# Four modulation jobs placed among the first projection jobs of an eight-core hybrid block

## The chip, the cores and the metric

The kernel runs as one program on all 8 cores of one Trainium2 chip. Each core computes the 128 output tokens of its own block of the grid (8 rows by 16 columns), and repeats for itself what all cores need (the RG-LRU scan and the long convolution see all tokens). The metric is the device time of the slowest core in microseconds. Engines: PE is TensorE, DVE VectorE, ACT ScalarE, POOL GpSimd, SP SyncE, which only issues DMAs here.

## What is computed

One layer of a hybrid backbone (D = 1024, 1024 latent tokens, 256 context tokens). Cut to what matters here:

```python
def modulation(cond, w, b):                       # w: ada_w (1024, 6 * 1024)
    m = jax.nn.silu(cond) @ w + b
    return jnp.split(m, 6, axis=-1)

sh_m, sc_m, gt_m, sh_f, sc_f, gt_f = modulation(c, ada_w, ada_b)
csh_m, csc_m, ... = modulation(c_ctx, ada_w, ada_b)
h  = rmsnorm(x, g_mix_pre) * (1 + sc_m) + sh_m    # first two sixths: needed at once
hc = rmsnorm(ctx, g_mix_pre) * (1 + csc_m) + csh_m
y  = mixer(h, hc, ...)    # h @ w_in -> Hyena convolution | window attention | RG-LRU -> @ w_out
x  = x + gt_m * rmsnorm(y, g_mix_post)            # the other four sixths: needed only here
h  = rmsnorm(x, g_ffn_pre) * (1 + sc_f) + sh_f    # and in the feed-forward part
x  = x + gt_f * rmsnorm(swiglu(h, ffn_w_gu, ffn_w_down), g_ffn_post)
```

## The kernel before

Products run in single precision by parts: each operand is split into a high part (an fp32r copy, made by ACT) and a low part (operand minus high part, made by POOL or DVE), and three matmuls are added up: high times high, low times high, high times low.

The first two sixths of the modulation (4 chunks of 512 columns) are computed at the start, since the input needs them. The other four sixths, 4096 columns, are cut into 16 *late modulation jobs* of 256 columns (`MODS`, `MOD_W`). Each multiplies the two SiLU columns (in `silp`, 32 columns wide) by a 1024 x 256 block of `ada_w`: 8 matmuls in four column groups of the array (`mod_sum`). ACT copies the result to a row tile and issues a small DMA that puts its four rows into `lrows`; one last job (number 16) turns all rows into columns.

The projection `h @ w_in` is a list of *jobs* over 22 features of 128 columns (`FEATS`), and PE follows the list `ORDER`, which `schedule` writes out. Jobs 0 to 5 are the features r0 and r1 (RG-LRU input) in thirds of the tokens, jobs 6 to 13 the features h0 and h1 (Hyena) in halves. These 14 see all 1280 tokens. Ahead of jobs 3 and 4 PE turns the window input (`turn_window`); behind jobs 7 to 10 it runs the four gate products of the RG-LRU (`GATES_AFTER`). From job 14 on come the 16 *window features* (v, g, k, q, h2), over the core's 384 window tokens (`win`) and, for k and v, the 256 context tokens, with the steps of the FFT convolution between them (`BETWEEN`, `AFTER`) and the 16 late modulation jobs (`MODS_AFTER`): two at v1, two at v2, and so on down to two at k3.

Job j writes PSUM bank j % 2. It starts when that bank has been evicted (`lfree`) and the high part of its weights is there (`lhi`, by ACT in `lat_split`); its last third waits for the low part (`llo` by POOL in `lat_rest`, `llod` by DVE).

SP issues all weight loads in one fixed order. `lat_raw(fi)` loads the weights of feature fi (512 KB) into one of two slots, once the weights of feature fi - 2 are split. `mod_weights(n)` loads the two halves of late job n's weights (2 x 512 KB) into a ring of two, when job n - 2 is done.

The local window input has its own tiles: `xmw` (written by DVE in `window_modulate`, behind jobs 2 and 4), `hw_hi` (ACT, `window_heads`, four copies of 128x384 at jobs 3 and 5) and `hw_lo` (POOL, `window_rests`). They are first read by job 14. `hw_hi` lies at offset 65536, 12288 bytes per partition.

The RG-LRU goes round between engines behind jobs 7 to 11: PE gates, ACT tanh, exp and root (`lru_gates`, `lru_decay`), DVE `lru_input` and the scans. DVE then does, in a fixed order: `own_input`, `short_conv`, the last scan and join, `convolve(0)` (first stage, butterflies, product with the filter, inverse butterflies), `gate`, `convolve(1)`, then the parts of the attention. PE's inverse transform (`inverse`) waits for DVE by `v_ok`.

Of the kernel before, what the change touches and what calls it, by code (L numbers as in the profile page):

```python
# [26 lines left out]
D = 1024  # L27
SEQ = 1024
CTX = 256
KT = D // P  # L30
# [40 lines left out]
MODS = 16  # L71
MOD_W = 256
MOD = -1
THIRDS = ((0, 448), (448, 896), (896, ALL))
# [3 lines left out]
def schedule():  # L78

    out = []
    mods = iter(range(MODS))
    win = lambda fi, z: out.append(("job", (fi, "win", 0, z)))

    def mod(n):
        out.extend(("job", (MOD, "mod", m, m + 1)) for _, m in zip(range(n), mods))

    out += [("job", (fi, "all", *THIRDS[c])) for c in range(3) for fi in range(2)]  # L90
    out += [("job", (fi, "all", a, z)) for fi in range(2, len(SEQ_FEATS)) for a, z in HALVES]
    for feat in WIN_FEATS:
        fi = FEATS.index(feat)
        if feat[0] in WIN_COLS:
            win(fi, WIN_COLS[feat[0]])
            out += AFTER.get(feat, ())
            mod(MODS_AFTER.get(feat, 0))
            if feat == ("q", 2):
                out.append(("job", (MOD, "mod", MODS, MODS + 1)))
        else:  # L100
            win(fi, WIN)
            out += BETWEEN.get(feat, ())
            mod(MODS_AFTER.get(feat, 0) if feat != ("v", 0) else 0)
            out.append(("job", (fi, "all", 0, CTX)))
            out += AFTER.get(feat, ())
            mod(MODS_AFTER.get(feat, 0))
    return out
# [5 lines left out]
MODS_AFTER = {("v", 1): 1, ("v", 2): 1, ("h2", 0): 1, ("k", 0): 1, ("h2", 1): 1, ("k", 1): 1, ("q", 0): 1,  # L113
              ("k", 2): 1, ("q", 1): 1, ("k", 3): 1}
# [4 lines left out]
MOD_JOB = [j for j, job in enumerate(JOBS) if job[0] == MOD]  # L119
# [114 lines left out]
def program(nc, A, out):  # L234
    ctx = ExitStack()
    with ctx:
# [100 lines left out]
        lada = [[at(f"lada{r}{h}", H_ + 5120 * (4 + 2 * r + h) + 1024, [KT // 2, MOD_W]) for h in range(2)] for r in range(2)]  # L337
        larow = at("larow", H_ + 40960 + 5120 * 6 + 1024, [2, MOD_W])
# [37 lines left out]
        def small(name, shape):  # L376
# [84 lines left out]
            sem(n) for n in ("wp_hi", "wp_lo", "wp_lop", "na_hi", "h2_hi", "h2_lo")]  # L461

# [99 lines left out]
        def _(sp):  # L562
# [112 lines left out]
            for fi in range(2, len(SEQ_FEATS) + 3):  # L675
                lat_raw(fi)
# [3 lines left out]
            def mod_weights(n):  # L680

                if n >= 2:
                    sp.wait_ge(ljob, MOD_JOB[n - 2] + 1)
                c0 = 2 * D + n * MOD_W
                for h in range(2):
                    sp.dma_start(lada[n % 2][h][:], ada[:, 4 * h:4 * h + 4, c0:c0 + MOD_W]).then_inc(ada_ld[n % 2], 16)
# [7 lines left out]
            mod_weights(0)  # L694
            mod_weights(1)
# [59 lines left out]
        def _(act):  # L755
# [229 lines left out]

            def key_heads(hp):

                act.activation(kh[hp][:], kT[hp][:], ACT.Copy).then_inc(kh_ok, 1)

            j = -1  # L990
            for what, *args in ORDER:
# [40 lines left out]
                if j == 3:  # L1032
                    window_heads(0)
                if j == 5:
                    window_heads(1)
# [126 lines left out]
        def _(pool):  # L1162
# [55 lines left out]

            window_rests(0)
            lat_rest(2)  # L1220
# [21 lines left out]
            for fi in SPLIT[3:]:  # L1242
# [19 lines left out]
        def _(dve):  # L1262
# [291 lines left out]
            def short_conv(c):  # L1554

                dve.wait_ge(lfree[1], 4 + c)
                x, y = p_hy[:, c, :], conv[c // 2][:, c % 2, :]
# [334 lines left out]
        def _(pe):  # L1892
# [254 lines left out]
            def mod_sum(j):  # L2147
# [3 lines left out]
                if n < MODS:  # L2151
                    pe.wait_ge(ada_ld[n % 2], 16 + 32 * (n // 2 + 1))
# [8 lines left out]
                ins.then_inc(ljob, 1)  # L2161

# [7 lines left out]
            for what, *args in ORDER:  # L2170
# [8 lines left out]
                elif what == "job":  # L2179
# [5 lines left out]
                    else:  # L2185
                        lat_job(j)
                    if j in GATES_AFTER:
                        if j == 7:
                            pe.wait_ge(lw_ld, 256)
                        lru_gates(GATES_AFTER[j])  # L2190
# [188 lines left out]
```

## Time and profile before

| | us |
|---|---|
| runs | 511.54, 514.73, 524.26 |
| median | 514.73 |
| the profiled execution | 513.0 |
| span of its slowest core (core 5) | 511.2 |
| spans of its cores | 499.4 to 511.2 |
| DMA over the span of core 5 | 107.82 MB, mean 211 GB/s |
| PE busy, PE weight loads | 447.7, 354.8 |
| DVE, ACT, POOL busy | 398.9, 262.8, 155.6 |

The profile is of one execution on its slowest core, core 5; all times of the trace count from that core's first instruction. About 1.8 us of the execution's own time lie outside the span. The rough course: filter and input up to 128 us, jobs 0 to 13 up to 217, window features up to 351, attention to 390, feed-forward part to the end. A share of busy time is a mean over stages with different limits, so the stage has to be read by itself: who waits last for whom.

### The profile page before, as it was taken

To read this page: it belongs to the slowest core of one execution; us is meant where nothing else is said; L and a number is where in the kernel's file an instruction comes from. 1 tells how busy PE (TensorE), PEld (TensorE's weight loads), DVE (VectorE), ACT (ScalarE), POOL (GpSimd) and SP (SyncE) were. 2 spreads that over 40 slices of the span, in tenths; PEclk is the share of its full clock that TensorE was granted. 3 is DMA by queue.
4 is the path that set the end of the run, shared out by engine and by line. 5 is a ranking of instruction groups with operands and counts; after the bars stand their busy time and mean duration, and the time that the engine had idled before them with its cause. 6 is when DMAs were issued, how large, how long until landed. Compare 5 with 4: busy or idle time off the path is not lost.

```text
span 511.2 us, 6746 instructions; the slowest of 8 cores (499.4 to 511.2 us)
## 1 busy us (share of the span) xinstructions
PE 447.7 (88%) x2546; PEld 354.8 (69%) x2546; DVE 398.9 (78%) x539; ACT 262.8 (51%) x391; POOL 155.6 (30%) x90
## 2 busy tenths in 40 slices
PE   3488949999899999999949899889699399998994
PEld 0344547888798556898838788679577388877773
DVE  3799074888339589799998966997746869999996
ACT  2252596674422997723213113123588477776772
POOL 0067133756048030220100010005526044542641
PEclk9999969999899999999979899989989699999998
DMA  7999865654411111097997998966969989999941
GB/s 188 297 326 292 283 177 154 198 152 118 141 33 41 43 41 42 1 244 230 265 255 207 267 291 262 257 199 172 337 203 337 302 312 295 317 300 324 320 172 41
DMA packets 77323, 107.82 MB, mean 211 GB/s; under 512 B 4955, under 2 KB 51657, under 8 KB 77163
## 3 DMA queue, kind: packets, MB, share of 16 engines
q1 hardware_dynamic: 76035, 103.48, 67.3%
q10 hardware_dynamic: 1256, 3.91, 2.5%
q8 instruction: 20, 0.33, 0.2%
q14 instruction: 12, 0.10, 0.1%
HBM read 102.58 MB, written 4.73 MB: 210 GB/s over the span
## 4 chain that ended last, share of the span: by engine, by line
PE 53%; DVE 17%; DMA 16%; SPq 6%; issue 4%; ACT 3%; DVEq 0%; ACTq 0%
PE ps L2077 16%; DVE wb_lo L504 13%; PE ps L2080 7%; DMA raw<-in_ktab 5%; PE ps L2255 5%; DMA lada<-in_ada_w 4%; PE ps L2093 3%; SPq L577 3%; PE ps L2154 3%; PE ps L1935 3%; PE ps L2120 2%; DMA wb<-in_w_out 2%; PE ps L1948 2%; PE ps L2062 2%; PE ps L1955 2%
## 5 line engine op out<-in xcount | busy, mean ns | idle before, releaser
L504 DVE TENSOR_TENSOR wb_lo<-wb,wb_hi 128x1024 fp32r<-128x1024 f32 (+1 forms) x57 | 91.9, 1668 | 4.0 <-ACT wb_hi L1058 3.9
L504 POOL TENSOR_TENSOR wb_lo<-wb,wb_hi 128x1024 fp32r<-128x1024 f32 (+1 forms) x23 | 57.6, 2505 | 79.7 <-ACT wb_hi L1058 79.7
L1058 ACT ACTIVATE wb_hi<-wb 128x1024 fp32r<-128x1024 f32 (+1 forms) x80 | 73.0, 986 | 10.6 <-PE ps L2255 5.1
L2077 PE MATMUL ps<-ha_hi,w_hi 128*128 128x512 f32 (+3 forms) x176 | 62.5, 366 | 4.9 <-ACT kT L905 2.8
L1175 POOL TENSOR_TENSOR w_lo<-raw,w_hi 128x1024 fp32r<-128x1024 f32 x10 | 25.8, 2578 | 128.0 <-ACT w_hi L898 128.0
L2077 PE MATMUL ps<-ha_lo,w_hi 128*128 128x512 f32 (+3 forms) x176 | 61.0, 357 | 0.0
L2077 PEld LDWEIGHTS ps<-ha_hi,w_hi 128*128 128x128 f32 x176 | 35.6, 202 | 14.3 <-issue 4.9
L2077 PEld LDWEIGHTS ps<-ha_lo,w_hi 128*128 128x128 f32 x176 | 35.8, 204 | 3.0
L2255 PE MATMUL ps<-wb_hi,h2T_hi 128*128 128x512 f32 (+1 forms) x96 | 36.6, 387 | 0.0
L2255 PE MATMUL ps<-wb_hi,h2T_lo 128*128 128x512 f32 (+1 forms) x96 | 36.1, 382 | 0.0
L2080 PE MATMUL ps<-ha_hi,w_lo 128*128 128x512 f32 (+3 forms) x176 | 35.3, 343 | 0.0
L2080 PEld LDWEIGHTS ps<-ha_hi,w_lo 128*128 128x128 f32 x176 | 29.5, 192 | 3.0
L1573 DVE TENSOR_TENSOR fx<-fx 128x512 f32<-128x512 f32 x50 | 30.5, 684 | 0.3
L1182 POOL TENSOR_TENSOR w_lo<-raw,w_hi 128x1024 fp32r<-128x1024 f32 x8 | 19.1, 2390 | 36.9 <-ACT w_hi L800 36.9
L2154 PE MATMUL ps<-lada,silp 128*32 128x256 f32 x256 | 18.0, 400 | 9.7 <-DMA lada<-in_ada_w 9.7
L898 ACT ACTIVATE w_hi<-raw 128x1024 fp32r<-128x1024 f32 x14 | 14.7, 1053 | 20.4 <-DMA raw<-in_w_in 15.1
L2255 PE MATMUL ps<-wb_lo,h2T_hi 128*128 128x512 f32 (+1 forms) x96 | 22.8, 376 | 1.5 <-DVE wb_lo L504 1.4
L1426 DVE TENSOR_TENSOR kev<-ktmp,ps 128x512 f32<-128x512 f32 x8 | 5.5, 688 | 23.5 <-ACT ktmp L853 23.5
L1198 POOL TENSOR_TENSOR eo_lo<-eo,eo_hi 128x1024 fp32r<-128x1024 f32 x6 | 15.1, 2546 | 28.7 <-DVE kmax L1325 28.7
L2077 PE MATMUL ps<-hw_hi,w_hi 128*128 128x384 f32 x64 | 23.4, 366 | 0.0
L2077 PE MATMUL ps<-hw_lo,w_hi 128*128 128x384 f32 x64 | 22.4, 351 | 0.0
L2255 PEld LDWEIGHTS ps<-wb_hi,h2T_lo 128*128 128x128 f32 x96 | 18.6, 194 | 3.6 <-DVE h2T_lo L1860 0.4
(288 smaller groups left out, 1052.4 us busy)
## 6 DMA issues: line engine op xcount, KB each, us to landing
wb<-in_ffn_w_gu SPq DMA_DIRECT2D x10, 2048.0 KB, 14.2
lada<-in_ada_w SPq DMA_DIRECT2D x32, 512.0 KB, 8.7
raw<-in_w_in SPq DMA_DIRECT2D x22, 512.0 KB, 8.0
wb<-in_ffn_w_down SPq DMA_DIRECT2D x5, 2048.0 KB, 12.6
ada<-in_ada_w SPq DMA_DIRECT2D x4, 2048.0 KB, 23.0
raw<-in_ktab SPq DMA_DIRECT2D x8, 512.0 KB, 9.0
spec<-kev SPq DMA_DIRECT2D x32, 128.0 KB, 2.2
kf<-spec SPq DMA_DIRECT2D x16, 256.0 KB, 7.6
```

The source lines that it names most:

```text
L504: engine.tensor_tensor(piece(i, p, wb_lo), piece(i, p, wb), piece(i, p, wb_hi).bitcast(F32), ALU.subtract).then_inc(signal, 1)
L577: sp.dma_start(ada0[q][:], ada[:, :, q * HALF:(q + 1) * HALF]).then_inc(ada_ld[q], 16)
L1058: act.activation(piece(i, p, wb_hi), piece(i, p, wb), ACT.Copy).then_inc(wp_hi, 1)
L1175: pool.tensor_tensor(w_lo[:, b, :], raw[:, fi % 2, :], w_hi[:, b, :].bitcast(F32), ALU.subtract).then_inc(llo, 1)
L1182: pool.tensor_tensor(w_lo[:, n % 2, :], raw[:, n % 2, :], w_hi[:, n % 2, :].bitcast(F32), ALU.subtract).then_inc(klo, 1)
L1573: link.mark(dve.tensor_tensor(rows(out), rows(a), rows(b), op))
L1935: pe.matmul(bank(k), w_hi[:, x, k * P:(k + 1) * P], eo_hi[:, k, r, :], start=i < 2, stop=False)
L2077: pe.matmul(dst, w_hi[:, b, k * P:(k + 1) * P], x[:, k, a:z], start=k == 0 and n == 0, stop=False)
L2080: ins = pe.matmul(dst, w_lo[:, b, k * P:(k + 1) * P], hi[:, k, a:z], start=False, stop=k == KT - 1)
L2093: ins = pe.matmul(ps[ee, 2 + g * 3 + part, 0:w_], l_w[ee, g * 4 + d * 2 + c, :], l_u[c][ee, o0:o0 + w_], start=True, stop=True)
L2154: ins = pe.matmul(ps[32 * (k % 4):32 * (k % 4) + 32, j % 2, 0:MOD_W], silp[:, k, :], lada[n % 2][k // 4][:, k % 4, :], start=k < 4, stop=k ...
L2255: ins = pe.matmul(ps[:, banks[b], 0:width], left(k)[x], chunk(i, ring)[:, k, b * width:(b + 1) * width], start=first and k == lo == x == 0 ...
```

## The change

Late modulation jobs 0 to 3 leave the job list (the list's jobs start at number 4; v1 and k3 lose their two each). Their sums (`early_sum`) run on PE behind jobs 2, 3, 4 and 5, into PSUM banks 2 and 3. Their weights come in halves of 512 KB, eight *chunks*, through a ring of three slots, `early`, that lies where `hw_hi` lies. ACT copies each result (`early_out`) and issues its row DMA. Since `hw_hi` can't be written before the ring is done with, its copies move from jobs 3 and 5 to jobs 7 and 9, and POOL's `window_rests` move behind the low parts of features 2 to 4 and of feature 5. SP issues chunks 0 to 2 ahead of the loads of features 2 and 3, and the other five, each behind a wait for a sum, ahead of those of features 4 to 8.

```diff
+EARLY = 4
+EARLY_AFTER = {2: 0, 3: 1, 4: 2, 5: 3}
...
-    mods = iter(range(MODS))
+    mods = iter(range(EARLY, MODS))
...
-MODS_AFTER = {("v", 1): 1, ("v", 2): 1, ("h2", 0): 1, ("k", 0): 1, ("h2", 1): 1, ("k", 1): 1, ("q", 0): 1,
-              ("k", 2): 1, ("q", 1): 1, ("k", 3): 1}
+MODS_AFTER = {("v", 2): 1, ("h2", 0): 1, ("k", 0): 1, ("h2", 1): 1, ("k", 1): 1, ("q", 0): 1, ("k", 2): 1, ("q", 1): 1}
...
+        early = [at(f"early{r}", 65536 + 4096 * r, [KT // 2, MOD_W]) for r in range(3)]
+        erow = [at(f"erow{r}", a, [MOD_W]) for r, a in enumerate((64512, 105472))]
...
+        early_ld = (ada_ld[2], ada_ld[3], dec_ld)
...
-            for fi in range(2, len(SEQ_FEATS) + 3):
+            def early_weights(c):
+
+                if c >= 3:
+                    sp.wait_ge(ada_mm, 5 + (c - 3) // 2)
+                n, h = c // 2, c % 2
+                c0 = 2 * D + n * MOD_W
+                sp.dma_start(early[c % 3][:], ada[:, 4 * h:4 * h + 4, c0:c0 + MOD_W]).then_inc(early_ld[c % 3], 16)
+
+            for c in range(3):
+                early_weights(c)
+            lat_raw(2)
+            lat_raw(3)
+            for c in range(3, 2 * EARLY):
+                early_weights(c)
+            for fi in range(4, len(SEQ_FEATS) + 3):
                 lat_raw(fi)
...
-            mod_weights(0)
-            mod_weights(1)
+            mod_weights(EARLY)
+            mod_weights(EARLY + 1)
...
+            def early_out(n):
+
+                act.wait_ge(ada_mm, 5 + n)
+                if n >= 2:
+                    act.wait_ge(row_mv[n % 2], 16 * (n // 2))
+                act.activation(erow[n % 2][:], ps[:, 2 + n % 2, 0:MOD_W], ACT.Copy).then_inc(arow_ok, 1)
+                act.wait_ge(arow_ok, 5 + n)
+                act.dma_start(lrows[n:n + 97:32, :], erow[n % 2][0:97:32, :]).then_inc(row_mv[n % 2], 16)
...
-                if j == 3:
+                if j - 1 in EARLY_AFTER:
+                    early_out(EARLY_AFTER[j - 1])
+                if j == 7:
                     window_heads(0)
-                if j == 5:
+                if j == 9:
                     window_heads(1)
                 if j == 7:
                     lru_decay(0, 0)
...
+            for fi in (2, 3, 4):
+                lat_rest(fi)
             window_rests(0)
-            lat_rest(2)
+            lat_rest(5)
             window_rests(1)
...
-            for fi in SPLIT[3:]:
+            for fi in SPLIT[6:]:
...
             def short_conv(c):
 
                 dve.wait_ge(lfree[1], 4 + c)
+                if c == 2:
+                    for r in range(2):
+                        dve.wait_ge(row_mv[r], 8 * EARLY)
...
-                    pe.wait_ge(ada_ld[n % 2], 16 + 32 * (n // 2 + 1))
+                    pe.wait_ge(ada_ld[n % 2], 16 + 32 * ((n - EARLY) // 2 + 1))
...
+            def early_sum(n):
+
+                if n >= 2:
+                    pe.wait_ge(arow_ok, 3 + n)
+                for k in range(KT):
+                    c = 2 * n + k // 4
+                    pe.wait_ge(early_ld[c % 3], 16 * (c // 3 + 2))
+                    ins = pe.matmul(ps[32 * (k % 4):32 * (k % 4) + 32, 2 + n % 2, 0:MOD_W], silp[:, k, :], early[c % 3][:, k % 4, :],
+                                    start=k < 4, stop=k >= 4)
+                ins.then_inc(ada_mm, 1)
...
+                    if j in EARLY_AFTER:
+                        early_sum(EARLY_AFTER[j])
                     if j in GATES_AFTER:
                         if j == 7:
                             pe.wait_ge(lw_ld, 256)
+                            pe.wait_ge(arow_ok, 4 + EARLY)
                         lru_gates(GATES_AFTER[j])
```

## Rows read from the trace of the kernel before

**Rows 1.** Chain that ended last, 120 to 367 us: start, length, what.

```profile
132.31 5.08 PE ps L2077 x16
...
139.01 1.31 PE ps L2049 x12
140.32 3.25 PE ps L2077 x16
...
145.19 1.31 PE ps L2049 x12
...
150.69 2.77 PE ps L2077 x16
...
154.85 3.67 PE ps L2077 x16
...
239.36 1.00 PE ps L2154 x16
...
296.86 7.11 PE ps L2132 x32
...
349.15 2.07 PE ps L2062 x16
```

**Rows 2.** Waits of PE, 125 to 350 us: total, times, longest.

```profile
PE ps L2154 <- DMA lada<-in_ada_w: 9.7, 3, 6.4
PE ps L2077 <- ACT kT L905: 2.8, 1, 2.8
PE ps L2077 <- DVE p_xr L1475: 1.8, 1, 1.8
```

**Rows 3.** Busy time by stretch: length, PE, PEld, DVE, ACT, POOL, PEclk, DMA, GB/s.

```profile
132.00:136.00 4.00, 3.69 (x11) 3.27 (x12) 0.76 (x4) 3.40 (x8) 0.00 (x0) 0.59 0.12 26
...
212.00:280.00 68.00, 61.57 (x452) 53.96 (x451) 63.98 (x87) 18.94 (x34) 7.78 (x3) 0.95 0.81 225
```

**Rows 4.** DVE in order of time: start, length, line, operation [idle before it].

```profile
178.41 3.52 DVE L1511 SCALAR_TENSOR_TENSOR l_i<-l_a,l_i 128x1280 f32<-128x1280 f32 x1
...
203.56 1.49 DVE L1511 SCALAR_TENSOR_TENSOR l_i<-l_a,l_i 128x1280 f32<-128x1280 f32 x1
...
212.26 1.49 DVE L1510 SCALAR_TENSOR_TENSOR l_i<-l_i,l_u 128x1280 f32<-128x1280 f32 x1 [2.82 <-ACT l_r L933]
...
280.66 1.23 DVE L1697 TENSOR_TENSOR w_lo<-raw,w_hi 128x1024 fp32r<-128x1024 f32 x1 [2.45 <-PE ps L2062]
...
295.05 2.49 DVE L1632 SCALAR_TENSOR_TENSOR fx<-fx 128x512 f32<-128x512 f32 x4
...
356.65 0.82 DVE L1793 CUSTOM_DVE_ANT_0 pr<-ps,tb 128x640 f32<-128x640 f32 x1 [3.13 <-PE ps L2201]
```

**Rows 5.** SP's queue in order of time, 95 to 345 us.

```profile
136.03 80.38 SPq L596 DMA_DIRECT2D raw<-in_w_in  x7
```

**Rows 6.** Line 596, 136 to 217 us: the seven w_in loads, issue to landing.

```profile
DMA to landing us min/median/max: 4.4/5.4/7.1
```

**Rows 7.** Tile lada, all 32 loads, issue to landing.

```profile
DMA to landing us min/median/max: 4.4/8.7/13.4
```

**Rows 8.** Tile larow: ACT's copy and DMA issue, duration ns min/median/max.

```profile
L982 ACT ACTIVATE larow<-ps x16: 378/384/387, 232.9 to 339.8; 128x256 f32<-128x256 f32 x16
L984 ACTq DMA_DIRECT2D lrows<-larow x16: 513/513/593, 233.3 to 340.2; - x16
```

**Rows 9.** ACT in order of time.

```profile
145.67 1.76 ACT L971 ACTIVATE hw_hi<-xmw 128x384 fp32r<-128x384 f32 x4
...
196.13 0.60 ACT L905 ACTIVATE p_hy<-ps 128x512 f32<-128x512 f32 x1 [2.55 <-PE ps L2080]
...
365.49 1.06 ACT L1058 ACTIVATE wb_hi<-wb 128x1024 fp32r<-128x1024 f32 x1 [3.11 <-DMA wb<-in_w_out]
```

**Rows 10.** POOL in order of time.

```profile
155.87 6.00 POOL L1217 TENSOR_TENSOR hw_lo<-xmw,hw_hi 128x384 fp32r<-128x384 f32 x4 [1.54 <-ACT hw_hi L971]
...
177.88 2.71 POOL L1175 TENSOR_TENSOR w_lo<-raw,w_hi 128x1024 fp32r<-128x1024 f32 x1 [12.68 <-ACT w_hi L898]
```

More of the change, by code:

```diff
@@ L118 @@
 LAST = [max(j for j, job in enumerate(JOBS) if job[0] == fi) for fi in range(len(FEATS))]
-MOD_JOB = [j for j, job in enumerate(JOBS) if job[0] == MOD]
+MOD_JOB = {job[2]: j for j, job in enumerate(JOBS) if job[0] == MOD}
 SEQ_JOBS = FIRST[len(SEQ_FEATS)]
@@ L680, in mod_weights @@
             def mod_weights(n):
-                if n >= 2:
+                if n >= EARLY + 2:
                     sp.wait_ge(ljob, MOD_JOB[n - 2] + 1)
```

## The prediction

> **What bounds the kernel now.** I read the chain of waits first, between the input stage and the attention. From 132 us to 351 us it runs almost without a break through TensorE (PE): job 2 starts at 132.31, job 6 at 154.85, and the last window job ends at 351.2 [rows 1]. The exceptions are loads. The view of PE's waits gives their sum: 9.7 us for modulation weights in three waits, and 2.8 us behind ScalarE (ACT), which itself sat behind a weight load [rows 2]. Read alone, this says that four modulation jobs fewer in the window stage must help.
>
> I then looked at VectorE (DVE) in the same stretch, and it says something else. Between 212 and 280 us DVE is busy 63.98 of 68 us [rows 3]. The order of time shows where its gaps are: 2.82 us before 212.26, behind ACT, and 2.45 us before 280.66, behind PE and ACT (it is the w_lo of feature k1) [rows 4]. Between these two DVE runs the RG-LRU join, the short convolutions and the whole first FFT convolution back to back, and then on to the last butterflies at 295.05 + 2.49 = 297.5. PE starts the inverse transform at 296.86 and needs DVE's last rows for its third pair, which starts two quarters of 7.11 us later, at 300.4 [rows 1, 4]. So DVE is 2.9 us ahead there: a second chain, almost as long as the one printed. Whatever delays DVE before 212 us comes back at the inverse transform, whether or not PE waits less for weights.
>
> **The change part by part.** *Four sums added early.* One modulation sum costs PE 1.00 us on the chain [rows 1]. PE has no gap between jobs 2 and 6, so four of them add 4.0 us there, and removing four later takes 4.0 us of work off a stage where DVE is the longer chain.
>
> *Their loads.* Behind the sixteen small l_w loads SP comes to its next load at 136.03 [rows 5]; that is where the first early chunks now stand. The chunks for the first sum are the first two, and PE has finished job 2 at 139.01. Loads of the same 512 KB in the same quiet stretch land after 4.4 to 7.1 us, median 5.4 [rows 6]. Three chunks and two w_in loads start together here, so I take the longest, 7.1, for the second chunk: issued at 136.6, there at 143.7. PE runs the half that the first chunk feeds (0.5 us), waits about 4.2 us, runs the other half and is done at 144.2. Job 2 itself shows what follows such a gap: its 16 high matmuls took 5.08 us, those of job 3 took 3.25, and between 132 and 136 us the granted clock was 0.59, a mean of the levels 1.2 and 2.4 GHz, with PE idle for 1.8 us before [rows 1 to 3]. So 1.8 us go at the lower level; I add them.
>
> The rest of the ring has three slots. Chunks 3 and 4 wait for the first sum, 5 and 6 for the second, 7 for the third. Job 3 with its turn covers 8.0 us of chunk 3, more than 7.1. Job 4 with its turn covers 5.5 us (145.19 to 150.69), against a median of 5.4: nothing. Job 5 covers only 4.16 us (150.69 to 154.85) plus the half sum of 0.5 against 5.4: 0.8 us of waiting. So PE comes to job 6 later by 4.0 + 4.2 + 1.8 + 0.8 = 10.8 us.
>
> Bounds: with the shortest landing, 4.4, the first wait is 1.4, no later one is left and the clock need not fall: 5.4 us. With the median of the modulation weights in the full window stage, 8.7 [rows 7], the waits are 5.7, 0.2, 2.8 and 2.3 and up to three of them cost 1.8 of clock: about 20 us. I stay with 10.8 because the quiet stretch is the same one.
>
> The Trainium skill (DMA: Bandwidth & Descriptors, Specifications and Anatomy of one DMA) has about 2 us fixed per DMA and some 358 GB/s per core from HBM. By that two chunks would land 4.9 us after the first issue, an estimate, and the sum would be about 3 us smaller; the landings of this stretch in [rows 6], up to 7.1, are above it, and decide here; the first rival below stands near the page.
>
> *Moved past on SP.* The eight early loads now stand ahead of the w_in loads of features 2 to 8. Feature 2's is needed by ACT only after job 4, feature 4's (behind the last ring wait) after job 7: no cost. ACT's four row copies (0.38 us each, then 0.51 to issue the row's DMA) fall where ACT waits for PE, so they cost nothing by themselves [rows 8]. Two added waits find their condition met: PE's before the first gates wants the fourth copy, made while job 6 runs, and DVE's before short_conv(2) wants rows that left some 60 us earlier. If the fourth copy came late, PE would hold the gates, and with them ACT.
>
> *Window parts moved on ACT and POOL.* The two groups of hw_hi copies (1.76 us each) leave jobs 3 and 5, where ACT is idle, for jobs 7 and 9. There ACT runs the gates of the RG-LRU without a gap, except 2.55 us before 196.13 [rows 9]. 3.5 us of work into 2.55 of cover: ACT's results come 1.0 us later to DVE, which waits for them at 212.26. POOL's eight hw_lo differences (the second four took 6.00 us) fall into the same stretch. While POOL ran w_lo at 177.88, a DVE step over two tensors took 3.52 us that took 1.49 without it at 203.56 [rows 4, 10]. DVE's waits for ACT in this stage cover most of that; I add 0.5, with bounds of 0 and 4 (two losses like that one).
>
> This last is a rule that speaks against the change: the Trainium skill (GPSIMD Engine Reference, Specifications) says that GpSimd's SBUF interfaces are shared with VectorE and collide with DVE instructions of two SBUF inputs. The trace agrees, 3.52 against 1.49.
>
> *What comes back.* DVE enters the window stage 10.8 + 1.5 = 12.3 us late. PE is ahead of it by then, because two sums and part of the weight waits are gone. So DVE's wait of 2.45 before 280.66 falls away, and so do the 2.9 us of lead at the inverse transform: 12.3 - 5.3 = 7.0 us late after it. Further on, PE and DVE hand over as before until the last DVE product. After feature k3 two sums (2.0) go, and with them the wait of 2.8 for k3's bank, since the next job takes the other one: PE's last job ends 4.8 us earlier against DVE. That releases the load of w_out (SP issues it behind the last job), for which ACT waits 3.11 us at 365.49, and the scores, for which DVE waits 3.13 at 356.65 [rows 1, 4, 9]. Both chains move, by 3.1 at least; I take 4.8, as ACT's is the later. Behind 365 us the order is unchanged.
>
> Sum: 513.0 (the profiled execution) + 7.0 - 4.8 = 515.2 us. The median of the three runs lies 1.7 above that execution and the lowest 1.5 below, so I add half of 1.7 and predict 516.0.
>
> **The rivals.** *The early loads come in time* (landings near 4.4): PE is 5.4 late instead of 10.8, so 510. For it: a load of this stretch did land after 4.4. Against it: the first pair cannot start before 136.03, PE is there at 139.0.
>
> *The early loads run at the pace of the window stage* and the ring of three is too short. The place is the four sums, the price 20 us instead of 10.8: 524.5. It decides over 2% once landings pass 8.7. For it: all eight cores ask for 2.5 MB at the same time. Against it: no load of this stretch took over 7.1.
>
> *PE's waits were the bound after all*, DVE follows: 12.5 us of waits go [rows 2], the sums balance, the early waits of 6.8 stay: 507; with early loads in time 500.5. For it: the printed chain. Against it: DVE's 63.98 of 68. The waits need not go either: each modulation weight still waits for the job two before it.
>
> **How the numbers follow.** DVE carries the delay: 0.66, 516.0. Loads in time: 0.18, about 510. Loads slow: 0.10, 524.5 or more. PE the bound: 0.06, of which most below 504.4. A measurement of this kernel tells about 2% from no change, so the bounds are 504.4 and 525.0. Faster 0.05, same 0.85, slower 0.10. The likeliest one's own range is 512 to 520. From 509 to 525 some 2 in 10 are left out, mainly the fastest cases and the slowest loads.
>
> **What would show it.** In the profile after: PE idle 3 to 5 us in front of the first early sum behind the loads of the ring, and under 1 us before the later ones; job 6 about 11 us later than 154.85; DVE's last wait before the convolutions near 224; no DVE wait for k1's split; inverse transform released by DVE instead of PE; ACT not waiting for w_out. I am wrong if the inverse transform starts later by the same 11 us or more (nothing comes back), if it starts no later than 297 (DVE was not the bound), or if the ring waits add up to over 10 us.

## The result, and the profile after

| | before | after |
|---|---|---|
| median of the comparison (6 runs each) | 511.18 us | 529.17 us |
| the profiled execution | 513.0 | 522.24 |
| span of its slowest core | 511.2 (core 5) | 520.4 (core 6) |
| ratio after / before | | 1.0217, interval 1.0134 to 1.0299 |

The change made the kernel slower, by 1.3 to 3.0 per cent. In four of the six executions after, two or four cores ran at a lower granted clock, and such executions are left out of the ratio, here and below; 522.24 and 522.51 remain after. That is 6 us above the 516.0 forecast. It lies inside the whole range of 509 to 525, but outside the 512 to 520 of the case held likeliest, and a ratio of 1.0217 lies on the slow side of the 2 per cent within which 0.85 of the chances had been put.

The spans by core of the profiled execution after come first:

```profile
core 0: 519.9 us, clock 0.954
core 1: 512.3 us, clock 0.966
core 2: 517.4 us, clock 0.963
core 3: 511.8 us, clock 0.973
core 4: 518.9 us, clock 0.957
core 5: 511.6 us, clock 0.967
core 6: 520.4 us, clock 0.954
core 7: 510.7 us, clock 0.966
```

The even cores are 6 to 10 us longer than their odd neighbours. Core 5, which was the slowest before and on which the whole prediction was worked out, went from 511.2 to 511.6. The chain of waits of core 6, 129 to 182 us, shows where the even cores lose their time:

```profile
135.59 0.59 SPq L686
...
136.22 9.38 DMA early<-in_ada_w
...
145.65 1.08 PE ps L2205 x8
146.73 2.75 PE ps L2084 x12
149.48 4.40 PE ps L2112 x16
...
155.50 1.00 PE ps L2205 x16
...
162.14 1.00 PE ps L2205 x16
...
167.51 1.00 PE ps L2205 x16
...
179.61 0.60 PE ps L2128 x4
```

The chain runs through the load of the second chunk: 9.38 us from issue to landing, against the 7.1 that I had taken. Line 2205 is the early sum; the second, third and fourth take 1.00 each and nothing stands in front of them. The PE waits of core 6 between 125 and 372 us say the same:

```profile
PE ps L2205 <- DMA early<-in_ada_w: 8.3, 2, 5.8
PE ps L2155 <- DVEq L1623: 4.7, 2, 4.3
PE ps L2249 <- DVE ql L1810: 4.2, 1, 4.2
PE ps L2189 <- DMA lada<-in_ada_w: 2.2, 3, 1.0
PE ps L2167 <- DVEq L1653: 2.1, 1, 2.1
```

The same view of core 5 has:

```profile
PE ps L2205 <- DMA early<-in_ada_w: 3.5, 2, 2.8
...
PE ps L2167 <- DVEq L1653: 2.9, 1, 2.9
```

The waits for late modulation weights in the window stage (line 2189) are down to 2.2 us on core 6, where they were 7.4, and to 1.1 on core 5, where they were 9.7 [rows 2]. In their place PE waits for DVE: in the forward transform (line 2155), in front of the attention's first scores (line 2249) and, as forecast, in the inverse transform (line 2167). Line 2205's 8.3 us are two waits of one sum, the first. Afterwards PE runs at the lower clock level for a while. The stretches of core 6 show it (length, then busy time of PE, PEld, DVE, ACT, POOL, granted clock, DMA share, GB/s):

```profile
136.00:140.00 4.00, 0.28 (x2) 0.00 (x0) 0.71 (x2) 0.20 (x1) 0.00 (x0) 0.78 0.39 87
140.00:144.00 4.00, 1.08 (x8) 0.20 (x8) 0.00 (x0) 0.00 (x0) 0.00 (x0) 0.50 0.94 259
144.00:148.00 4.00, 2.35 (x15) 1.55 (x16) 0.40 (x1) 0.00 (x0) 0.00 (x0) 0.50 1.03 293
148.00:152.00 4.00, 4.00 (x15) 3.70 (x15) 2.20 (x4) 0.00 (x0) 0.00 (x0) 0.52 0.85 278
```

0.50 is the level of 1.2 GHz. It held to nearly 152 us, after an idle stretch that began at 136.3. The turn of the window input took 2.75 us instead of 1.31 and the high products of job 3 took 4.40 instead of 3.25 (core 5 before, [rows 1]).

The whole span can be cut at three starts: the first gate product (PE; "the gates" below), the fourth `lru_input` (DVE) and the last step of `gate` (DVE).

| stretch | core 6 before, after | core 5 before, after | forecast |
|---|---|---|---|
| start to first gate product | 163.56, 179.54: +16.0 | 165.70, 171.42: +5.7 | +10.8 |
| to the fourth lru_input | 46.56, 50.49: +3.9 | 46.56, 50.50: +3.9 | +1.5 |
| to the last gate step | 89.32, 87.43: -1.9 | 91.74, 86.78: -5.0 | -5.3 |
| to the end of the span | 205.86, 202.94: -2.9 | 207.2, 202.9: -4.3 | -4.8 |
| span | 505.3, 520.4: +15.1 | 511.2, 511.6: +0.4 | +2.2 |

The first row mixes in when a core's input stage is done: in this execution core 5 ended job 2 at 134.60 instead of 138.85. From the end of job 2 to the first gate product it is 26.9 us on both cores before, and after 36.8 on core 5 (+10.0) and 43.3 on core 6 (+16.4).

### The profile page after: what moved, and what is told of

It reads as the page before. It is cut to its first block, busy times and chain, and to the rows that moved or that the text cites. A ratio compares the mean times of both kernels' runs of the same rounds, so it can differ in the third digit from the quotient of the medians.

```text
span 520.4 us, 6745 instructions; the slowest of 8 cores (510.7 to 520.4 us)
## 1 busy us (share of the span) xinstructions
PE 447.0 (86%) x2546; PEld 351.2 (67%) x2546; DVE 405.0 (78%) x539; ACT 262.3 (50%) x391; POOL 170.0 (33%) x90
## 4 chain that ended last, share of the span: by engine, by line
DVE 43%; PE 25%; DMA 9%; issue 8%; SPq 7%; ACT 7%; DVEq 0%; ACTq 0%
DVE wb_lo L509 13%; DVE fx L1608 5%; DMA raw<-in_ktab 4%; PE ps L2304 4%; PE ps L2112 4%; SPq L582 3%; PE ps L1970 2%; PE ps L1983 2%; PE ps L1990 2%; DVE fx L1680 2%; SPq L673 2%; PE ps L2115 2%; DMA early<-in_ada_w 2%; DVE l_i L1543 2%; DMA xstat<-in_x 2%
## 5 line engine op out<-in xcount | busy, mean ns | idle before, releaser
L1205 POOL TENSOR_TENSOR w_lo<-raw,w_hi 128x1024 fp32r<-128x1024 f32 x10 | 28.5, 2855 | 153.2 <-ACT w_hi L917 153.1
L2112 PE MATMUL ps<-ha_hi,w_hi 128*128 128x512 f32 (+3 forms) x176 | 59.9, 354 | 2.0 <-DVE p_xr L1507 1.7
L2112 PE MATMUL ps<-ha_lo,w_hi 128*128 128x512 f32 (+3 forms) x176 | 58.3, 345 | 0.0
L2112 PEld LDWEIGHTS ps<-ha_hi,w_hi 128*128 128x128 f32 x176 | 33.7, 192 | 11.2 <-issue 4.9
L2112 PEld LDWEIGHTS ps<-ha_lo,w_hi 128*128 128x128 f32 x176 | 33.8, 192 | 2.9
L1212 POOL TENSOR_TENSOR w_lo<-raw,w_hi 128x1024 fp32r<-128x1024 f32 x8 | 19.1, 2392 | 36.4 <-ACT w_hi L819 36.4
L1228 POOL TENSOR_TENSOR eo_lo<-eo,eo_hi 128x1024 fp32r<-128x1024 f32 x6 | 15.1, 2549 | 28.0 <-DVE kmax L1357 28.0
L2304 PEld LDWEIGHTS ps<-wb_hi,h2T_hi 128*128 128x128 f32 x96 | 18.6, 193 | 3.4 <-issue 0.3
L2304 PEld LDWEIGHTS ps<-wb_hi,h2T_lo 128*128 128x128 f32 x96 | 18.5, 193 | 3.5 <-DVE h2T_lo L1895 0.4
```

The source lines that it names most:

```text
L1205: pool.tensor_tensor(w_lo[:, b, :], raw[:, fi % 2, :], w_hi[:, b, :].bitcast(F32), ALU.subtract).then_inc(llo, 1)
L1212: pool.tensor_tensor(w_lo[:, n % 2, :], raw[:, n % 2, :], w_hi[:, n % 2, :].bitcast(F32), ALU.subtract).then_inc(klo, 1)
L1228: pool.tensor_tensor(eo_lo[:, k].rearrange("p x c -> p (x c)"), eo[:, k].rearrange("p x c -> p (x c)"), eo_hi[:, k].bitcast(F32).rearrange ...
L2112: pe.matmul(dst, w_hi[:, b, k * P:(k + 1) * P], x[:, k, a:z], start=k == 0 and n == 0, stop=False)
L2304: ins = pe.matmul(ps[:, banks[b], 0:width], left(k)[x], chunk(i, ring)[:, k, b * width:(b + 1) * width], start=first and k == lo == x == 0 ...
```

## The experiments

Two theories stood at the start. The first: the delay at the gates comes from the early loads (their landing, and the clock behind the gap), 3.9 us more come from the window parts beside the RG-LRU, and DVE's chain carries both to the end. The rival: PE stays the bound, and the sums or the sharing of DMA bandwidth by themselves cost what is seen.

**Window parts back.** The ring of the early weights lies in the room of `p_hy` (free until job 6), and the window parts stand at jobs 3 and 5 again, as before the change.

```diff
-        early = [at(f"early{r}", 65536 + 4096 * r, ...
+        early = [at(f"early{r}", P_HY + 4096 * r, ...
...
-                if j == 7:
+                if j == 3:
                     window_heads(0)
-                if j == 9:
+                if j == 5:
                     window_heads(1)
...
-            for fi in (2, 3, 4):
-                lat_rest(fi)
             window_rests(0)
-            lat_rest(5)
+            lat_rest(2)
```

> The changed kernel with the ring of three laid into the room of p_hy, so that the hw_hi copies and the hw_lo differences can go back to jobs 3 and 5; loads as in the changed kernel. My theory: POOL's hw_lo differences stretch DVE's RG-LRU steps and hold ACT behind them, 3.9 us between the first gate product and the fourth lru_input. They go, so the stretch from the first gate product to the end falls from 340.5 to about 336.6 us on every core, while the first gate product still starts at 171 to 179.5: 518 us. Rival: DVE's waits for ACT cover what POOL takes, as I had forecast for the most part: under 1.5 us of gain, 521 to 522.

Measured: ratio 1.0102 (1.0068 to 1.0136), against 1.0217 for the change, and 517.8 us in the profiled execution, as the theory had it. First gate product to fourth lru_input is 46.6 on every core, the value of before, and from the first gate product to the end all cores need 335.6 to 336.6 us instead of 339.4 to 340.9 after. So the window parts cost 4 us at the end, and all of it shows, which fits a DVE chain that has no slack left.

**Window parts alone, and POOL's alone.** The kernel before with nothing but this move, once whole, once with ACT's copies left at jobs 3 and 5.

```diff
-                if j == 3:
+                if j == 7:
                     window_heads(0)
-                if j == 5:
+                if j == 9:
                     window_heads(1)
...
+            for fi in (2, 3, 4):
+                lat_rest(fi)
             window_rests(0)
-            lat_rest(2)
+            lat_rest(5)
             window_rests(1)
```

(POOL alone has the second of the two parts only.)

> The kernel before, with nothing of the modulation moved; only the hw_hi copies go to jobs 7 and 9 and the hw_lo differences behind the low parts of features 2 to 4 and of feature 5, as in the change. My theory: DVE comes 3.9 us later out of the RG-LRU, and on cores where PE sets the inverse transform (0, 3, 5, 7) the lead of 2.9 us and the wait of 2.45 us for k1 take it up; the slowest core is one of these, so the time stays within 2 us of the kernel before. Cores 1, 2, 4 and 6, where DVE sets the attention, end up to 3.9 us later. Rival: DVE is the only bound everywhere, 515 us.

> The kernel before with POOL's window_rests alone moved behind the low parts of features 2 to 4 and of feature 5; ScalarE's copies stay at jobs 3 and 5. It splits the 3.9 us that both moves together cost between the first gate product and the fourth lru_input. Theory (GpSimd's differences beside VectorE's two-tensor steps are the cost): 49 to 50.5 from the gates to the fourth lru_input instead of 46.56, nearly all of the 3.9, and a ratio of 1.005 to 1.014. Rival (ScalarE's four copies between its tanh and exp steps are the cost): 46.6 to 48, ratio 1.00.

Both expectations missed. Measured: both moves 1.0141 (1.0013 to 1.0269) instead of no change, POOL alone 0.9997 (0.9962 to 1.0032) instead of 1.005 or more. First gate product to fourth lru_input on core 5: 46.56 before, 48.94 with POOL alone (+2.4, not nearly all of the 3.9), 50.49 with both (a further +1.5). POOL and DVE of the changed kernel, core 5, in order of time, show what lies behind the 2.4:

```profile
187.81 10.18 POOL L1247 TENSOR_TENSOR hw_lo<-xmw,hw_hi 128x384 fp32r<-128x384 f32 x4
...
201.55 8.52 POOL L1247 TENSOR_TENSOR hw_lo<-xmw,hw_hi 128x384 fp32r<-128x384 f32 x4
```

```profile
189.23 2.19 DVE L1544 TENSOR_TENSOR l_i<-l_i,l_r 128x1280 f32<-128x1280 f32 x1
191.46 3.51 DVE L1548 TENSOR_TENSOR_SCAN l_h<-l_a,l_i 128x1280 f32<-128x1280 f32 x1
195.11 1.99 DVE L1542 SCALAR_TENSOR_TENSOR l_i<-l_i,l_u 128x1280 f32<-128x1280 f32 x1
```

The four differences take 10.18 and 8.52 us where four took 6.00 [rows 10], and DVE's steps that take 1.49 by themselves [rows 4] take 1.99 and 2.19, the scan 3.51 for 2.82. This is no matter of one core: in every profile of this document, on all eight cores, the three steps of `lru_input` take 1.49 to 1.50 us while POOL is idle, and every longer one ran beside POOL. My half microsecond for this was too little by 1.9.

Why do 2.4 us cost nothing in the kernel before, and 3.9 us about a per cent? (The two intervals overlap a little. In the profiled executions the means over the cores from the gates to the end are further apart: 342.8 us before, 341.9 with POOL alone, 348.7 with both.) The slack that I had named (k1's split and the inverse) is not the answer. With both moves PE has a wait that it did not have before, 1.1 to 3.3 us over the cores, shown here on core 4 (a turn of the convolution's channels, line 2106, which needs DVE's `short_conv`):

```profile
PE ps L2106 <- DVEq L1564: 3.3, 1, 3.3
...
PE ps L2079 <- ACT p_hy L905: 0.6, 1, 0.6
```

With POOL's move alone the same wait is 0.7 at most on every core. So DVE's lead over PE at that turn is about 2 us at most. My working looked for DVE's lead further on. Where the rest of the loss with both moves comes from, some 2 us behind this turn, stays open.

**Four left out.** The kernel before without late modulation jobs 0 to 3: no loads, no sums, no rows; their columns of the modulation stay zero. The lines are against the changed kernel; the window parts go back as above.

```diff
-            for c in range(3):
-                early_weights(c)
...
-            for c in range(3, 2 * EARLY):
-                early_weights(c)
...
-                if j - 1 in EARLY_AFTER:
-                    early_out(EARLY_AFTER[j - 1])
...
-                    if j in EARLY_AFTER:
-                        early_sum(EARLY_AFTER[j])
```

> The kernel before with late modulation jobs 0 to 3 left out altogether (no loads, no sums, no rows; their columns of the modulation stay zero). It measures what taking them out of the window stage is worth by itself. Theory (VectorE's chain from the gates on is the limit once they are gone): the gates at the same time as before, then 335 to 338 us to the end instead of 337 to 347: 503 to 506 us, ratio about 0.98, and all of the gain of e6 plus its 4.0 us. Rival (PE and its waits were the bound there): 12.5 us of waits and 4.0 of sums go, 497 us, ratio 0.967.

Measured: 0.9829 (0.9735 to 0.9923); gates at the time of before (mean over the cores 164.4 both times), then 334.8 to 339.4 us to the end on six cores (344 on cores 2 and 3, at a granted clock of 0.92), before 336.5 to 347.0. That is what the window stage can give back: 1.7 per cent (0.8 to 2.7). The rival's 0.967 lies outside the interval, so PE and its waits were not the only bound. DVE's chain takes over: on six cores PE now waits 4.2 us for DVE in front of the attention's first scores, where it waited 2.4 at most before.

**Loads first, and both.** Chunks 0 to 2 are issued ahead of the sixteen small gate weights (`l_w`), at 124 to 126 us instead of 133 to 137; once with the window parts as in the change, once with them back.

```diff
+            for c in range(3):
+                early_weights(c)
             for g, name in enumerate(("lru_wa", "lru_wi")):
...
-            for c in range(3):
-                early_weights(c)
             lat_raw(2)
```

> The changed kernel with one thing moved: SP issues early chunks 0 to 2 ahead of the sixteen l_w loads instead of behind them, some 10 us earlier. My theory: on one core of each pair (0, 2, 4, 6) the first sum waits 8 us for its chunks and PE then runs at the lower clock level, on the other core 2 to 4 us; with the chunks there, the waits in front of the first sum are under 0.5 us on all cores, the first gate product starts 4 to 5 us later than in the kernel before (167 to 171 us) instead of 6 to 16, and the stretch from there to the end stays at 340.5 us. The time is 511 to 514 us. Rival: what comes before the gates is hidden, because the RG-LRU steps on ACT and DVE set the time anyway: no change from 522.

> Both at once: early chunks 0 to 2 ahead of the l_w loads, and the ring in the room of p_hy with the window parts back at jobs 3 and 5. My theory: the two terms add up. First gate product at 167 to 171 us, 336.6 us from there to the end: 505 to 509 us, up to 1% under the kernel before. Rival: the four sums on the path of PE cost what the window stage gives back, and no more than the kernel before is reached: 511 to 513.

Both missed. Measured: 1.0232 (1.0094 to 1.0371) and 1.0112 (0.9973 to 1.0251), not told apart from the same kernels without the move (1.0217 and 1.0102). PE of the first of them, core 5, in order of time:

```profile
138.44 1.07 PE L2205 MATMUL ps<-early,silp 128*32 128x256 f32 x16
...
145.76 0.64 PE L2205 MATMUL ps<-early,silp 128*32 128x256 f32 x8
151.06 1.08 PE L2205 MATMUL ps<-early,silp 128*32 128x256 f32 x8 [4.66 <-DMA early<-in_ada_w]
152.07 2.82 PE L2084 MATMUL ps<-ident,xin_w 128*128 128x128 f32 x12
```

The first sum no longer waits. The second one waits 2.1 to 6.4 us (over both kernels and all cores), and the lower clock follows it there. SP's queue of the same core tells why:

```profile
126.21 1.90 SPq L675 DMA_DIRECT2D early<-in_ada_w  x3
128.15 8.27 SPq L683 DMA_DIRECT2D l_w<-in_lru_wa  x8
136.46 4.97 SPq L683 DMA_DIRECT2D l_w<-in_lru_wi  x8
141.48 1.19 SPq L601 DMA_DIRECT2D raw<-in_w_in  x2
142.71 11.81 SPq L675 DMA_DIRECT2D early<-in_ada_w  x4
```

The fourth chunk needs the slot of the first, free at 139.4, and SP is at the small loads until 141.4: 13.3 us for sixteen loads of 16 KB. It comes to the fourth chunk at 142.71, and that lands 8.3 us later. The wait has moved one sum on.

**All chunks resident.** No slot is used twice; four chunks are loaded after the next to last filter spectra are stored, into the room of the input tokens, and four behind the weights of features 2 and 3.

```diff
+        early = [... for c, a in enumerate((102400, 98304, 94208, 90112, *range(P_HY, P_HY + 16384, 4096)))]
...
             spectrum_store(6)
+            sp.wait_ge(x_tp, KT * len(TURNS))
+            for c in range(4):
+                early_weights(c)
             spectrum_store(7)
```

> Four early sums as in the changed kernel, but all eight chunks have a slot of their own (no ring, so no wait for a sum): four lie where the input tokens lay and are loaded at about 112 us, ahead of the window input; four lie in the room of the Hyena features and are loaded behind the weights of features 2 and 3. The window parts stand at jobs 3 and 5 as before the change. Theory (what the early sums cost beyond their own 4.0 us is the landing of their loads and the lower clock behind that gap): no PE wait for early weights, the first gate product 4 us later than before (at 167 to 171 instead of 162 to 166.4), then 335 to 338 us to the end as in the run with the window parts moved back: 505 to 508 us, ratio 0.985 to 0.99. Rival (the loads take the bandwidth of something else that PE needs, the filter's spectra or the window input): the first window turn starts 4 us or more later, the gates at 173 or later, and 511 to 516 us.

The rival came in, at a higher price than it had named: 1.0165 (1.0057 to 1.0273), gates at 173.2 to 179.5, 522.2 us. No core waits for early weights, and all wait for the window input, 7.6 to 10.9 us (1.2 to 2.3 before). Core 5, PE's waits and SP's queue:

```profile
PE ps L2109 <- DVE p_xr L1504: 10.9, 1, 10.9
```

```profile
118.66 2.05 SPq L667 DMA_DIRECT2D early<-in_ada_w  x4
120.75 5.33 SPq L631 DMA_DIRECT2D spec<-kev  x4
126.12 1.07 SPq L675 DMA_DIRECT2D xin_w<-in_x_win  x1
```

SP could issue the four only at 118.66, when the last tokens had been turned out of their room, not at 112 as I had expected, so the 2 MB fell just ahead of the window input, whose load left at 126.12 instead of 119.46 in the changed kernel and took 12.8 us to land instead of 9.0. The stretch of 118 to 136 us has no room for them.

**First pair early.** Chunks 0 and 1 alone are loaded at 106 us, where the queue has room; the other six from 135 us on, chunks 2 and 3 ahead of the weights of features 2 and 3. Every chunk has a slot of its own, and the window parts are back.

```diff
+            sp.wait_ge(x_tp, 2 * KT)
+            early_weights(0)
+            early_weights(1)
             spectrum_store(6)
             spectrum_store(7)
...
+            early_weights(2)
+            early_weights(3)
             lat_raw(2)
             lat_raw(3)
+            sp.wait_ge(x_tp, KT * len(TURNS))
+            for c in range(4, 2 * EARLY):
+                early_weights(c)
```

> As the run with resident chunks, but only the first two of the eight are loaded ahead, at about 105 us (before the last two filter spectra are stored); the other six come behind the sixteen small gate weights at 136 us, chunks 2 and 3 ahead of the weights of features 2 and 3. No slot is used twice. Window parts at jobs 3 and 5. Theory (the queue is full between 118 and 136 us and has room before and after): no wait for early weights at the first sum, under 1 us at the second, first window turn 1 us later than before the change (its job plus one sum), first gate product at 166 to 170.5 (4.0 later than before), then 335 to 338 to the end: cores at 502 to 508, time 505 to 510, ratio 0.99. Rival (any load put into this stretch delays the filter's spectra or the window input): PE's wait before job 2 grows from 1.3 to 2.3 us to 4 or more, gates at 172 or later, 513 us or more.

Measured: 0.9948 (0.9914 to 0.9981), faster than the kernel before by 0.2 to 0.9 per cent. The queue of SP on core 5:

```profile
106.33 1.13 SPq L667 DMA_DIRECT2D early<-in_ada_w  x2
...
120.97 0.45 SPq L675 DMA_DIRECT2D xin_w<-in_x_win  x1
...
134.82 1.12 SPq L667 DMA_DIRECT2D early<-in_ada_w  x2
```

The gates come 5.0 us later than before (mean over the cores 169.4), of which 4.0 are the sums; waits of 0 to 2.9 us are left, more than expected, in front of the second sum (cores 1, 2, 4, 6) or the third (cores 0, 3, 4, 7). From the gates to the end it is 335.0 to 336.3 on every core. The same four sums in the same places as in the change, and 2.7 per cent less time: 1.2 for the window parts (1.0217 to 1.0102 above), and 1.5 for where the loads stand in SP's queue. The ring adds nothing to this, as no sum but the first waited in the kernel with the window parts back.

**Three variations.** (1) The first sum behind job 1 instead of job 2, in PE's wait for the window input; (2) in addition chunks 2 and 3 ahead of the small gate weights; (3) only two sums moved, behind jobs 1 and 5, and the two late jobs behind k3 taken out of the window stage.

```diff
-EARLY_AFTER = {2: 0, 3: 1, 4: 2, 5: 3}
+EARLY_AFTER = {1: 0, 3: 1, 4: 2, 5: 3}
...
-EARLY = 4
-EARLY_AFTER = {2: 0, 3: 1, 4: 2, 5: 3}
+EARLY = 2
+EARLY_AFTER = {1: 0, 5: 1}
```

> As the run before, with the first early sum behind job 1 instead of job 2, in the 1.3 to 2.3 us in which PE waits for the window input's VectorE work anyway. Theory: that sum costs nothing, the gates come 3.0 us later than before the change (165 to 169.5), 504 to 509 us, 1 us under the run before. Rival (PE's wait before job 2 hangs on the order of PE itself): no difference from the run before.

> The run with the first sum in the gap, but chunks 2 and 3 are issued at 125 us, ahead of the sixteen small gate weights, instead of at 136 behind them. Theory (what is left of the loads' cost is the wait of 1.7 to 4.2 us before the second sum): no wait for early weights, the gates 3.0 us later than before the change (166 to 169 instead of 166.8 to 173), 335 to 338 to the end: 503 to 507 on the cores, 507 to 510 us. Rival (at 125 us the window input is still landing, and the chunks delay it): the wait moves to p_xr before job 2, gates as in the run before, 511 to 514.

> Two late jobs moved instead of four: one behind job 1 (in the gap), one behind job 5; the two behind feature k3 leave the window stage, those at v1 stay. Theory: gates 1.0 later than before (163 to 167.4); at the inverse transform PE is the later one again for lack of the two at v1 (0 to 2.9 back), the two behind k3 give 4.8 back: 505 to 510 us, within 2 us of the run with four. Rival (the gain of the window stage comes from v1's jobs): 512 to 515.

Measured: 0.996 (0.9927 to 0.9992), 0.9955 (0.9902 to 1.0007), 0.9978 (0.9942 to 1.0014). (1) The wait in front of job 2 went to 0 to 0.5 us as expected, but the longest wait for early weights, in front of the second or the third sum, went from 0 to 2.9 us up to 1.7 to 4.2, since SP issues chunks 2 and 3 at 134 to 138 whatever PE does, and the others behind them; the gates came no earlier (mean 170.6). (2) With chunks 2 and 3 issued at 122 to 128 no core waits at the second sum; at the third the wait is 0 to 2.9, against the expectation of none. The gates' mean is 168.0, as expected, though the time tells no difference. (3) The gates are those of before (164.6), and from there it is 337.0 to 345.2 us, so two jobs fewer give less back than four. None is told apart from the run with four by its time.

**The w_in loads behind.** The changed kernel, with the loads of features 2 and 3 put behind chunks 3 and 4. The run asks why half of the cores wait twice as long as the others for the same two chunks. The stretches of cores 4 and 5 of the changed kernel:

```profile
core 4: us, PE busy (x) PEld busy (x) DVE busy (x) ACT busy (x) POOL busy (x), PEclk, DMA share, GB/s
...
136.00:138.00 2.00, 0.00 (x0) 0.00 (x0) 0.53 (x1) 0.00 (x0) 0.00 (x0) 1.00 0.18 24
138.00:140.00 2.00, 0.00 (x0) 0.00 (x0) 0.00 (x0) 0.00 (x0) 0.00 (x0) 1.00 0.79 200
...
core 5: us, PE busy (x) PEld busy (x) DVE busy (x) ACT busy (x) POOL busy (x), PEclk, DMA share, GB/s
...
136.00:138.00 2.00, 0.64 (x8) 0.16 (x8) 0.00 (x0) 0.00 (x0) 0.00 (x0) 1.00 1.06 364
138.00:140.00 2.00, 1.23 (x13) 0.82 (x13) 0.00 (x0) 0.00 (x0) 0.00 (x0) 0.88 1.04 331
```

```diff
             lat_raw(2)
             lat_raw(3)
-            for c in range(3, 2 * EARLY):
+            for c in range(5, 2 * EARLY):
                 early_weights(c)
```

(with chunks 3 and 4 issued ahead of `lat_raw(2)`).

> The changed kernel with the loads of features 2 and 3 moved behind chunks 3 and 4, so that 1.5 MB start together at 136 us on each core instead of 2.5 MB. In the changed kernel the even cores wait 7.8 to 8.7 us for early weights and the odd ones 1.8 to 3.9, and while the odd core of a pair moves some 340 GB/s the even one moves under 70. Theory (the two cores of a pair share the path, and the one whose loads start first goes first): the odd core is done with its 1.5 MB about 2.5 us sooner, the even cores' waits fall by 2 to 3 us, the odd ones' stay; time 2 to 3 us under the changed kernel, 519 to 520. Rival (each core has its own path, and its own w_in loads slow its chunks): the waits fall by about the same on all cores, or stay on all.

Measured: 1.0193 (1.0136 to 1.0251), and the expectation missed: the longer wait changed sides. From SP's first early issue to the start of the first sum's second half (us, with the time of the issue):

| pair | change: even core, odd core | w_in behind: even, odd |
|---|---|---|
| 0, 1 | 8.32 (issue at 136.92), 5.55 (133.40) | 8.51 (134.70), 7.79 (134.30) |
| 2, 3 | 9.60 (134.54), 5.59 (133.08) | 5.43 (133.84), 8.61 (135.32) |
| 4, 5 | 9.86 (135.15), 5.53 (133.24) | 5.70 (135.15), 7.92 (135.92) |
| 6, 7 | 10.06 (135.59), 5.56 (134.52) | 5.40 (135.47), 8.45 (136.62) |

In three pairs the roles are swapped, and the core that issues first (by its own count of time) is again the one with 5.4 to 5.7. In the pair whose two issue within 0.4 us of each other, both take 8. So it is no property of even cores. Nor is it an order over all eight: core 6 issues at 135.47 and takes 5.40, core 1 at 134.30 and takes 7.79. What fits all eight pairs is that within a pair the earlier one goes first. This is argued and not shown outright, since each core's times count from its own first instruction and no run tells how far apart these lie. The later one's time fell from 8.3 to 10.1 down to 7.9 to 8.6 with 1 MB less per core, the earlier one's stayed. The earlier one's waits rose all the same, from 1.8 to 3.9 us up to 4.0 to 5.3, because its job 2 ended sooner against its issue. What the two share is not shown. The time did not follow: the gates' mean is 175.6 (after 175.0), and some cores lose more behind the gates (core 0 takes 346.7 us from there to the end); why stays open.

## Why the prediction missed its size

*What held.* DVE carries the delay: the inverse transform is released by DVE, the waits for modulation weights in the window stage fall from 5.6 to 12.5 us over the cores to 5.0 at most without a gain of that size, and leaving the jobs out altogether gains 1.7 per cent, not 3.3. A sum costs 1.00 us. The later three sums do not wait (0, 0 and 0.8 forecast). ACT no longer waits for w_out. On core 5, for which it was worked out, the sum holds term by term up to job 6: 4.0 for the sums, 3.5 of waiting for 4.2, 2.1 of lower clock for 1.8, no later wait for 0.8, in all 10.0 for 10.8 (0.4 of it not assigned). What comes back behind the gates is of the size worked out there too: 5.0 for 5.3 and 4.3 for 4.8. That core 5's span moved by 0.4 where 2.2 was forecast is in part luck: its job 2 ended 4.25 us sooner in this execution, which no term of the forecast stands for.

*The step that failed: the landing of the first two chunks, taken as one figure for all cores.* I took 7.1 us for the second chunk, the longest of seven loads of one core, and argued that "the quiet stretch is the same one". It landed after 4.9 us on the odd core of each pair and after 7.6 to 9.4 on the even one, and the slowest core sets the time. On core 6 the first wait was 8.3 us instead of 4.2 and the lower clock cost 3.7 instead of 1.8 (1.2 in the first sum, 1.4 in the turn, 1.1 in job 3's high products; in all 16.4 from job 2's end to the gates: 4.0 of sums, 8.3, 3.7, and 0.4 that I have not assigned). The rows of before were of one core, whose loads of that stretch no neighbour had been compared with. By time, the rival of slow loads (524.5) came nearer than the forecast, with its place in the first pair only: the ring of three was long enough. From the Trainium skill's figures (DMA: Bandwidth & Descriptors, Specifications and Anatomy of one DMA) I had estimated 4.9 us from the first issue to the landing of both chunks, with a fixed part of 2 us that the page has for DMAs issued by GpSimd, while these are SP's. Measured to the start of the second half sum, the earlier cores come to 5.5 us, near the estimate, the later ones to 8.3 to 10.1.

*The second step, mis-sized: the window parts.* 1.5 forecast, 3.9 measured: ACT 1.5 for 1.0, POOL 2.4 for 0.5. I had charged POOL's eight differences with 0.5, a quarter of the one loss that I had read (3.52 for 1.49 [rows 4]). The Trainium skill (GPSIMD Engine Reference, Specifications) says that GpSimd's SBUF interfaces are shared with VectorE; the trace agrees in both directions, DVE's steps taking 1.99 to 2.19 us for 1.49 and POOL's four differences 10.18 for 6.00. The rows of before had the size in them: POOL's w_lo ran from 177.88 to 180.59, and the step that DVE began at 178.41 ended at 181.93 [rows 4, 10], 1.34 us after it, about as if the step of 1.49 had waited for POOL to finish.

*The third, a matter of cores.* The slack that the delay could use up was read from core 5 alone. From the fourth lru_input to the last gate step the cores took 87.0 to 93.3 us before, and 85.8 to 87.5 after, so there was nothing to give back on core 2 and 7.5 us on core 7. Core 6 had 89.3 and gave back 1.9 there, where core 5 gave 5.0: before the change its DVE had waited 1.2 us for k1's split instead of 2.45, and had been 1.7 us ahead at the inverse transform instead of 2.9 (rows of core 6 before, below). Behind that it gave 2.9 instead of 4.3; it had no wait for k3's bank to lose. The prediction's own sign of being wrong, an inverse transform later by 11 us or more, came true on the even cores: it starts 17.3 us later on core 6 (292.25 to 309.52) and 11.9 to 18.5 on the four, but 3.0 on core 5. Of the 12.9 us by which core 6's own change (15.1) exceeds 2.2, 5.2 are the first step, 2.4 the second, 5.3 the third; 5.9 of it did not show in the kernel's time, since core 6 was that much shorter than core 5 before. Without this the time would have been 526.3 and outside the stated range (511.2 and 15.1); that it came out within it is luck.

```profile
277.28 1.22 DVE L1697 TENSOR_TENSOR w_lo<-raw,w_hi 128x1024 fp32r<-128x1024 f32 x1 [1.22 <-PE ps L2062]
...
291.67 2.49 DVE L1632 SCALAR_TENSOR_TENSOR fx<-fx 128x512 f32<-128x512 f32 x4
```

## What to carry to other kernels

A load that is due soon after it is issued has to be priced per core, not per kernel: look at the neighbour's loads in the same microseconds, and take the later core of a pair. Work moved out of a full stage is worth what the second-longest chain leaves, and that chain's lead has to be read at the first place where the two engines meet, on every core. With the window parts back in place, moving the first two loads to where the queue was empty (106 us) turned a loss of 1.0 per cent into a gain of 0.5 with the same arithmetic; moving them a little earlier in a full queue only moved the wait.

## What was not expected of the hardware

- Two cores of a pair (4 and 5), loads of 512 KB issued 1.9 us apart, each by its own count of time: between 136 and 140 us the earlier moved 364, then 331 GB/s, the later 24, then 200. Over the four pairs two chunks took 5.5 to 5.6 us for the one and 8.3 to 10.1 for the other.
- Sixteen loads of 16 KB held SP's queue for 9.9 us (124.87 to 134.78 on core 5 of the run with the first pair early), and for 13.3 on core 5 (11.9 to 15.0 over the cores) when three loads of 512 KB stood just ahead.
- On core 6 the lower clock level (granted clock 0.50 to 0.52) was there from 140 us on in an 8.3 us wait with one half sum in it, was still there when PE took up its work at 145.65, lasted until about 152, and cost 3.7 us. On core 5 a wait of 3.5 us cost 2.1.
- DVE's steps of 128x1280 in `lru_input` took 1.49 us with POOL idle, 1.99 to 2.19 beside its differences of 128x384, and up to 3.68 beside its differences of 128x1024, on every core alike.
